# The five engines' turn plans of a two-layer hybrid decoder replaced, and one wait for the scan's carry added

**Profile.** The page is one execution under the profiler, slowest core; times in us unless marked ns, Lnnn a source line. Parts: engine busy times, 40 slices in busy tenths (PEclk is TensorE's granted clock), DMA queues, the critical chain, the costliest instruction groups (busy, mean ns, idle before and its releaser), DMA issues.

```text
span 2328.9 us, 34324 instructions; the slowest of 8 cores (2322.3 to 2328.9 us)
## 1 busy us (share of the span) xinstructions
PE 2249.8 (97%) x11543; PEld 1035.1 (44%) x11543; DVE 1305.0 (56%) x2336; ACT 950.1 (41%) x1516; POOL 376.5 (16%) x507
## 2 busy tenths in 40 slices
PE   2999999999899999999999999999999999999998
PEld 1444444444344444444444444444444444444447
DVE  6686373338766542778374337295376871284215
ACT  4345164253872741641154117433286451353112
POOL 2111301022000304000400030001300001330112
PEclk8999999999999999999999999999999999999999
DMA  8888768766644667668766677986769866458732
GB/s 255 187 169 172 155 129 186 135 119 135 147 69 85 132 128 137 126 140 184 157 132 130 138 146 156 190 197 135 131 140 218 178 156 108 71 83 180 152 60 85
DMA packets 148044, 333.82 MB, mean 143 GB/s; under 512 B 53665, under 2 KB 62241, under 8 KB 147874
## 3 DMA queue, kind: packets, MB, share of 16 engines
q0 software_dynamic: 50544, 162.19, 44.5%
q1 hardware_dynamic: 97330, 169.43, 23.4%
HBM read 454.35 MB, written 40.40 MB: 212 GB/s over the span
## 4 chain that ended last, share of the span: by engine, by line
PE 87%; DVE 6%; issue 3%; ACT 2%; DMA 2%; DVEq 0%; SPq 0%; ACTq 0%; POOLq 0%
PE ps L472 47%; PE ps L515 21%; PE ps L535 3%; PE ps L667 2%; PE ps L721 2%; PE ps L651 2%; PE ps L585 1%; PE ps L597 1%; DVE xT_sb L1542 1%; PE ps L705 1%; PE ps L841 1%; DVE Yreg L1572 1%; PE ps L573 1%; DMA ring<-ada_r 1%; PE ps L558 1%
## 5 line engine op out<-in xcount | busy, mean ns | idle before, releaser
L472 PE MATMUL ps<-HA,ring 128*128 128x512 bf16 x2752 | 603.8, 379 | 0.7 <-DVE sqt L1472 0.4
L472 PE MATMUL ps<-HB,ring 128*128 128x512 bf16 x2720 | 598.1, 380 | 5.1 <-DMA ring<-win_r 2.3
L515 PE MATMUL ps<-Ureg,ring 128*128 128x512 bf16 x2464 | 540.5, 379 | 0.0
L1458 DVE TENSOR_TENSOR Ureg<-ps,Ureg 128x512 bf16<-128x512 f32 x352 | 240.6, 686 | 412.0 <-PE ps L472 346.6
L1054 ACT ACTIVATE Ureg<-ps 128x512 bf16<-128x512 f32 x352 | 208.0, 595 | 557.7 <-PE ps L472 555.3
L472 PEld LDWEIGHTS ps<-HB,ring 128*128 128x128 bf16 x2720 | 264.2, 98 | 326.2 <-issue 16.0
L472 PEld LDWEIGHTS ps<-HA,ring 128*128 128x128 bf16 x2752 | 266.3, 98 | 320.8 <-issue 7.7
L515 PEld LDWEIGHTS ps<-Ureg,ring 128*128 128x128 bf16 x2464 | 240.6, 98 | 288.8 <-issue 0.5
L2123 POOL DMA_DIRECT2D ring<-win_r x176 | 94.2, 535 | 1059.1 <-PE ps L472 856.1
L1079 ACT ACTIVATE Yreg<-ps 128x512 f32<-128x512 f32 x112 | 66.7, 596 | 406.2 <-PE ps L515 406.2
L1651 DVE SCALAR_TENSOR_TENSOR ring<-ring,cond 128x1024 f32<-128x1024 f32 x128 | 162.7, 1271 | 97.4 <-DMA ring<-ada_r 97.4
(11 more groups left out here) (243 smaller groups left out, 1946.6 us busy)
## 6 DMA issues: line engine op xcount, KB each, us to landing
ring<-win_r POOLq DMA_DIRECT2D x176, 512.0 KB, 6.7
ring<-ada_r SPq DMA_DIRECT2D x128, 512.0 KB, 4.7
ring<-wout_r POOLq DMA_DIRECT2D x112, 352.0 KB, 5.3
Xs_scr<-xT_sb SPq DMA_DIRECT2D x24, 512.0 KB, 8.7
xT_sb<-Xs_scr SPq DMA_DIRECT2D x24, 512.0 KB, 8.6
xT_sb<-x_r SPq DMA_DIRECT2D x16, 512.0 KB, 11.7
xT_sb<-Rd_scr SPq DMA_DIRECT2D x16, 512.0 KB, 6.8
ring<-glu_r POOLq DMA_DIRECT2D x14, 512.0 KB, 6.2
```

Source lines behind the costliest of these rows:

```text
L472: i = e.matmul(PS(bank), rb(("win", s, p, m), k * 256 + which * 128), h_at(s, p, k, nn * 512), start=(k == 0), stop=(k == 7))
L515: i = e.matmul(PS(bank), rb(key, kk * 128), u_at(m, nn), start=(m == 0), stop=(m == NM - 1))
L1458: e.tensor_tensor(out=u_at(m, nn), in0=PS(bank), in1=u_at(m, nn), op=ALU.mult).then_inc(*gt(("gate", s, p, m, nn)))
```

**Old kernel.**

| what | value |
|---|---|
| time, median of 3 runs | 2334.59 us (2333.0 to 2349.88) |
| span of the profiled execution, slowest core | 2328.9 us (all cores 2322.3 to 2328.9) |
| mean granted TensorE clock, by core | 0.992 to 0.993 |
| TensorE matmuls busy | 2249.8 us, 97% |
| VectorE, ScalarE, GpSimd busy | 1305.0 us (56%), 950.1 us (41%), 376.5 us (16%) |
| chain that ended last, by engine | PE 87%, DVE 6%, issue 3%, ACT 2%, DMA 2% |

**Task.**

```python
def sublayer(x, fn, mod_k, g_pre, g_post, res_weight):
    shift, scale, gate = mod_k[:, 0, None, :], mod_k[:, 1, None, :], mod_k[:, 2, None, :]
    h = rmsnorm(x, g_pre) * (1.0 + scale) + shift
    y = rmsnorm(fn(h), g_post)
    return x + res_weight * gate * y

def swiglu(h, w_in, w_out):                     # D = 1024, D_FF = 2816
    a, b = jnp.split(h @ w_in, 2, axis=-1)
    return (jax.nn.silu(a) * b) @ w_out

def reference(x, c, ...):
    cond = jax.nn.silu(c)
    for l in range(2):
        mod = (cond @ ada_w[l] + ada_b[l]).reshape(-1, 3, 3, 1024)
        x = sublayer(x, swiglu, mod[:, 0], ..., 0.5)
        # layer 0: (causal pooling over windows 2, 4, 8, 16 || spatial gating in
        #          chunks of 128) of one projection, then a projection back
        # layer 1: projection, complex diagonal SSM (a scan over the sequence,
        #          64 groups x 64 states), gelu, then a gated projection
        x = sublayer(x, mixer, mod[:, 1], ..., 1.0)
        x = sublayer(x, swiglu, mod[:, 2], ..., 0.5)
    return x
```

**Change tried.** The words of all five plans are new; the strands and what their steps do are the same, so each engine issues the same operations in another order. Two events are added: the last VectorE operation of each scan step of the first half, which writes the carry that the second half starts from, now has a name, and SyncE's reload of `x` after the second spill waits for the last of them. The plans are cut here to the first two lines of each.

```diff
--- before.py
+++ after.py
...
     "pe": """
-d n16 d78 s4 d4 s20 d7 s d2 s d s17 d s5 d7 s4 d4 s4 n2 s16 d6 s4 d2 s2 d s2 d7 s16 d2 s d s d s d s2 d2 s3 d s16 d5 s4 d2 s d5 s3 d3 s16 d4 s d s d
-s3 d4 s2 d3 s d4 s16 d4 s2 d3 s d2 s d s3 d3 s17 d11 n2 d107 p d3 p d6 p d10 p d17 n2 d2 n d23 n2 d n d119 x4 d s d2 x18 d x2 d x4 d45 x6 d2 s x2 d s
...
+n6 d n10 d75 s d s d s4 d s2 d5 s16 d4 s6 d s d s d5 s16 d3 s2 d2 s2 d s d2 s3 n d3 n d2 s16 d3 s2 d2 s d s2 d s d3 s18 d6 s2 d2 s2 d s d s3 d3 s16
+d10 s2 d2 s2 d3 s d s2 d s d5 s16 d3 s4 d s2 d4 s2 d3 s16 d5 s2 d s4 d3 s d s d s16 d18 n d n d97 p d6 p2 d2 p d28 n2 d7 n d29 n2 d2 n d108 x3 d x2 d
...
     "act": """
-s n5 s2 n s n s n4 e3 n3 e n23 e12 s2 e2 s e s6 e2 n3 s n s e n s4 n3 s e n e n s6 n2 e2 n s3 e s4 e s e s e s3 e s2 e2 s3 e s5 e3 s5 e s2 n e3 s n s4
-n e n2 e2 n e2 n3 e n4 e n6 e5 n4 e12 n e n e n e n e n5 e n3 e n3 e n2 e n2 e2 n e n2 e2 n5 e n3 e n2 e n2 e n4 e n4 e25 x10 s x2 s2 x s4 x e s4 e
...
+e n2 s4 n s n8 e2 n4 e n22 e10 s e s e2 s3 e n s2 n2 s e s e2 s3 e s n s n s n2 e s n s2 e s n2 e s3 e s e2 s6 e s n2 e s2 n s e n e s2 e s2 e n e s7
+e3 s n e s3 e s3 e s5 e2 n2 e4 n4 e n e n6 e n e3 n2 e3 n2 e3 n e4 n e n2 e n3 e n e n4 e2 n2 e3 n e n5 e n e3 n e n e n2 e2 n5 e n2 e n2 e n e n2 e2
...
     "dve": """
-s2 m s66 m n4 m n m5 n s m9 n m5 n g10 s10 g s6 g s3 m s3 g s3 g s7 g s4 g s2 g s6 g s8 g s3 m s3 g s4 g2 s7 g s5 m s g s6 g s3 m g s2 g s3 g s2 m s3
-g s4 m s3 g s3 g s2 g m s3 g s5 m g s2 m s g s3 g m g s2 g n2 m g n4 g n g n2 g m n4 g2 n3 m g m g2 m g2 m g2 m g m g2 m g m g3 m g2 m g2 n5 g n2 m n2
...
+m s46 m s3 n s2 n s m2 s3 m5 s n m2 s m n s m s n s2 m2 n s2 n s m2 s n m s m2 s m2 s2 g7 s3 g s5 g s3 g s2 g s2 m s4 g s2 g s6 g s6 g s g s9 g m s3
+g2 s8 g s3 g s6 g s g s6 m s2 g s4 g s4 m g s5 g s g2 s5 m s2 g s g s3 m s4 g s g s8 g m s3 g s2 g s5 g m g s2 m2 n g n g2 n m n g n g n2 g n4 m g2 m
...
     "pool": """
-r2 t8 r9 a3 r a2 r2 a r2 a r6 a r a4 r7 a r a r a r a r a r a r a r a r a r a r a r a r32 a r a r a r3 a r a r a r a r a r a r a r a r a r23 a7 r a5
-r17 a r a r a r a r a r a r a r a r a r a r a r a r27 a r a r a r a r a r a r a r a r a r a r a r a r27 a r a r a r a r a r a r a r a r a r a r a r a
...
+r2 t5 r2 t2 r t r6 a r a4 r a r3 a2 r2 a r2 a r a r3 a r8 a3 r2 a2 r2 a r a4 r3 a r a r31 a r3 a r4 a3 r a r a r a r3 a3 r a r23 a r a2 r a3 r a6 r17
+a r2 a2 r a r a r a2 r a2 r2 a2 r a r29 a2 r a r3 a3 r2 a r a3 r a2 r29 a2 r a r2 a r a r a r2 a r a r a2 r a2 r31 a r a2 r a r3 a2 r3 a r2 a2 r a2 r
...
     "sp": """
-x2 s3 x24 m s6 x7 s x m s8 m s3 m s3 m s m s2 m s m s3 m s2 m s3 m s6 m16 x m x m x2 m x3 m x s3 m13 s m x4 m3 x4 m33 s m s3 m s m s2 m s2 m s m s2 m
-s m s m s2 m35 x4 m x2 m x2 m s46 x8 s2 x s x2 s3 x s x3 s x s38 x32
...
+s2 x3 s x23 s5 x m x2 s x5 s4 m s2 m s6 m s2 m s2 m s m s2 m s5 m3 s m5 s m3 s m2 s2 m3 s m s m2 x m2 x s x2 s x m2 x3 s m s2 m12 s x m x3 m3 x4 m32 s
+m s m s2 m s m2 s4 m s m s m s m s m3 s3 m31 x2 m2 s2 x2 s x2 m s2 x m x s10 m s31 x9 s x s x s2 x s x2 s x s x s39 x32
...
@@ -2076,7 +2077,7 @@
                     yield
                 if p == 0:
                     for im, op in ((0, ALU.subtract), (1, ALU.add)):
-                        tt(CST.f(o_carry + im * 128 + pairs * 4, [[1, 4]]), X.f(o_b + im * 512 + 508, [[256, 4]]), X.f(o_tmp + im * 512 + 508, [[256, 4]]), op)
+                        tt(CST.f(o_carry + im * 128 + pairs * 4, [[1, 4]]), X.f(o_b + im * 512 + 508, [[256, 4]]), X.f(o_tmp + im * 512 + 508, [[256, 4]]), op, ("carry", blk, q))
                         yield
 
             def small():
@@ -2292,6 +2293,7 @@
                     yield from spill(1, k)
                 for k in range(8):
                     w.wait_ge(q_act, ("sq", 4, 0, 0, k))
+                    w.wait_ge(vs, ("carry", 3, 1))
                     yield from reload(1, k)
                 for k in range(8):
                     w.wait_ge(vn, ("px", 4, 0, 1, k))
```

More of the change, by code:

```diff
@@ L104 @@
     "pe": """
-d n16 d78 s4 d4 s20 d7 s d2 s d s17 d s5 d7 s4 d4 s4 n2 s16 d6 s4 d2 s2 d s2 d7 s16 d2 s d s d s d s2 d2 s3 d s16 d5 s4 d2 s d5 s3 d3 s16 d4 s d s d
-s3 d4 s2 d3 s d4 s16 d4 s2 d3 s d2 s d s3 d3 s17 d11 n2 d107 p d3 p d6 p d10 p d17 n2 d2 n d23 n2 d n d119 x4 d s d2 x18 d x2 d x4 d45 x6 d2 s x2 d s
-d2 x2 d s d x2 d4 s x d x d3 s d x2 s7 d2 s d2 x3 d x d s d12 s d2 s4 d s2 p s2 d9 p s4 d p s5 d4 s d s3 d4 s4 p d10 p d5 p d2 p d n2 d2 p d n d6 p d
-p2 d p2 n p2 d p2 n p n d8 p2 d20 n2 d4 n d12 n2 d2 n d18 s d2 s d6 s4 d s4 d7 s d2 s5 d s4 d11 s d3 s2 d s3 d s4 d13 s d4 s5 d2 s4 d50 p2 d p d5 p
@@ L109 @@
[L109 to L112, removed]
@@ L113 @@
-d40 p d11 p d24 p2
+n6 d n10 d75 s d s d s4 d s2 d5 s16 d4 s6 d s d s d5 s16 d3 s2 d2 s2 d s d2 s3 n d3 n d2 s16 d3 s2 d2 s d s2 d s d3 s18 d6 s2 d2 s2 d s d s3 d3 s16
+d10 s2 d2 s2 d3 s d s2 d s d5 s16 d3 s4 d s2 d4 s2 d3 s16 d5 s2 d s4 d3 s d s d s16 d18 n d n d97 p d6 p2 d2 p d28 n2 d7 n d29 n2 d2 n d108 x3 d x2 d
+s d x d2 x3 d x4 d3 x d x2 d2 x d x d4 x2 d x d2 x d x d2 x3 d9 x d9 x d10 x3 d x2 s x d x2 d2 s d x d s x2 d x3 d s d4 s d2 s3 d s2 d s x s2 d3 x d2
+x3 d x d s d6 s d3 s2 d s3 d s p d s2 d10 s3 p s d s p s4 d4 s d s3 d p d s3 d s d14 p d5 p n2 d3 n d2 p d p d p d3 p4 d n p3 d n p2 n p d p d30 n2 d3
@@ new lines @@
+n d10 n2 d2 n d18 s d6 s d s4 d s d s3 d6 s d3 s2 d s d s d s d3 s d s2 d s d13 s d2 s d4 s6 d s d s d12 s d4 s d s d4 s2 d s d s d s2 d2 s d32 p d p
+d p d7 p d24 n2 d2 n d27 n2 d2 n d109 p d2 p d8 p d2 p d26 n2 d5 n d28 n2 d2 n d203 p d7 p2 d6 p d35 n2 d2 n d29 n2 d11 n d183 p d4 p2 d6 p d22 n2 d2
+n d24 n2 d2 n d63 s16 d9 s6 d3 s10 d6 s d3 s d5 s16 d6 s d3 s d s16 d14 s d3 s d3 s16 d3 s d s12 d7 s5 d7 s d4 s d2 s16 d4 s18 d47 s d4 s d27 s d7 s
+d14 p d3 p2 d4 p d8 p d5 n2 d3 n d4 p d p d6 p2 d p d3 p d2 n2 d n d3 p d3 p d4 p d p d14 p d2 p d2 p d p d2 p d8 n2 d n d19 n2 d2 n d14 s16 d3 s2 d
@@ L114 @@
+s4 d s2 d2 s2 d2 s2 d2 s4 d3 s2 d9 s14 d3 s2 d3 s2 d2 s12 d8 s4 d10 s d2 s d4 s9 d2 s7 d s2 d10 s3 d s13 d3 s d2 s d7 s16 d3 s2 d5 s16 d23 s d5 s d28
+s2 d113 p3 d4 p d8 n d3 n2 d n d4 n2 d3 n2 d2 n d3 n d n2 d6 n d n d3 n d3 n d17 p d p d15 p d17 p d195 p d p d44 p d9 p d41 p d14 p d32 p2
 """,
     "act": """
-s n5 s2 n s n s n4 e3 n3 e n23 e12 s2 e2 s e s6 e2 n3 s n s e n s4 n3 s e n e n s6 n2 e2 n s3 e s4 e s e s e s3 e s2 e2 s3 e s5 e3 s5 e s2 n e3 s n s4
-n e n2 e2 n e2 n3 e n4 e n6 e5 n4 e12 n e n e n e n e n5 e n3 e n3 e n2 e n2 e2 n e n2 e2 n5 e n3 e n2 e n2 e n4 e n4 e25 x10 s x2 s2 x s4 x e s4 e
@@ new lines @@
+e3 s n e s3 e s3 e s5 e2 n2 e4 n4 e n e n6 e n e3 n2 e3 n2 e3 n e4 n e n2 e n3 e n e n4 e2 n2 e3 n e n5 e n e3 n e n e n2 e2 n5 e n2 e n2 e n e n2 e2
+n5 e7 n2 e14 x5 e x3 e s x s3 x s7 x s4 e2 s8 x s x s7 e s3 e3 x4 s2 x2 e2 s3 x e x2 e x s2 e x e3 s n4 e n q e2 n e3 n3 e n q n e2 n q e n q n2 e n3
+e n q2 e q e2 q2 n q n q2 n q n q n e q2 n13 e4 n7 e5 n4 e2 n5 e n e3 n3 e n e2 n2 s n2 e2 s n3 s2 e n s2 e2 n s n2 e n9 e2 s3 n s3 n s8 e s2 e s12 e
+s e3 s e s e5 s e s e3 s e2 s e34 n e n e2 n2 e3 n4 e n4 e n e n4 e n e3 n e n2 e n2 e n e n2 e2 n e n e n3 e n4 e2 n e n e2 n e2 n e4 n e2 n2 e3 n3
@@ new lines @@
+e4 n2 e n2 e n6 e n2 e n2 e2 n e2 n e n3 e n2 e2 n6 e n4 e n2 e n6 e40 n e n e2 n4 e3 n2 e4 n5 e n2 e n4 e4 n e n e n2 e n e6 n4 e2 n e n2 e4 n e n e3
+n e5 n e3 n e n e2 n e5 n e4 n2 e4 n e n2 e2 n3 e n2 e2 n6 e2 n2 e n2 e2 n e n e n e n4 e n3 e n7 e2 n4 e n4 e25 s e s e2 s e s e4 s2 e2 s e2 s e2 s2
+e7 s2 e5 s2 e3 s e s e3 n4 e2 n q n2 e n2 q n4 e n2 e n3 q e n e q3 e n q n3 e n q2 n2 e2 q n q n e n3 e n3 q e n4 q n2 e n3 e q2 n q n e n4 e n3 e n2
+e n3 e n e n e3 n5 e n2 e3 n2 e n2 e n e n5 e n e n5 e2 n2 e4 s2 e5 s2 e5 s2 e2 s e s e4 s3 e4 s e5 s e9 s e s e3 s e6 q2 e3 q2 e q2 e q2 e2 q e2 q2 e
@@ L126 @@
+q e2 q2 e q2 n5 e n4 e n5 e n4 e n4 e2 n7 e n2 e n e n5 e n3 e6 n e n e5 n2 e42 n e n e8 n2 e7 n2 e6 n2
 """,
     "dve": """
-s2 m s66 m n4 m n m5 n s m9 n m5 n g10 s10 g s6 g s3 m s3 g s3 g s7 g s4 g s2 g s6 g s8 g s3 m s3 g s4 g2 s7 g s5 m s g s6 g s3 m g s2 g s3 g s2 m s3
-g s4 m s3 g s3 g s2 g m s3 g s5 m g s2 m s g s3 g m g s2 g n2 m g n4 g n g n2 g m n4 g2 n3 m g m g2 m g2 m g2 m g m g2 m g m g3 m g2 m g2 n5 g n2 m n2
-g n4 g n4 g n3 g n m n g n6 g n3 g n2 g m n4 g n m n2 g m g n5 g n3 g m g3 m g2 m g4 m g12 m g5 m g2 s m2 s25 m s17 m s4 m s2 m g2 m g2 m g4 s17 m s4
@@ L131 @@
[L131 to L138, removed]
@@ L139 @@
-g2 s4 g s17 g s8 g s10 g s5 g s7 g s11 g s5 g s4 g s14 g s5 g s2 g s6 g s11 g s8 g2 s7 g s8 g s4 g s13 g s6 g s4 g s9 g s9 g s5 g36 n4 g n2 g n7 g n2
-g n8 g n2 g n7 g2 n16 g3 n g n g n2 g n4 g n2 g4 n2 g n3 g4 n2 g n7 g3 n8 g38 n3 g n2 g n3 g n3 g n g n2 g n g n g n g n2 g n g n g n g n2 g2 n g n g
-n g n g2 n4
+m s46 m s3 n s2 n s m2 s3 m5 s n m2 s m n s m s n s2 m2 n s2 n s m2 s n m s m2 s m2 s2 g7 s3 g s5 g s3 g s2 g s2 m s4 g s2 g s6 g s6 g s g s9 g m s3
```

(22 more changed lines are left out.)

**Estimate beforehand.** TensorE was taken to bound the kernel, with only its 79.1 us without a matmul open to change. The sum was 2334.6 - 2 (opening) - 4 (600 to 800 us) - 4 (scattered waits) = 2324.6 us; predicted 2325, within 2300 to 2345.

**After the run.** The kernel now needs 3.0% more time.

The new turns made the kernel slower. It took 2404.6 and 2408.2 us against a median of 2335.5 us before; the ratio is 1.030, 95% interval 1.0255 to 1.0348. In its other two executions (2766.6 and 2810.9 us, the second of them the profiled one; the median of all four is 2587.4 us) the cores of one die or of both were granted 0.81 to 0.83 of TensorE's full clock, and such executions of either kernel are left out of every comparison here.

What follows compares the result with a forecast made beforehand.

Steps and rivals of the forecast that it cites:

- The bound: Whole kernel: matmuls busy 2249.8 of 2328.9 us, none removed, so only the 79.1 us without a matmul can change.
- the last 130 us: End of the kernel: one of three places where TensorE's time without a matmul lies, 8.4 us lost there.
- The opening, a gain of 2 us: Before 58 us: VectorE's first-input strand starts after 46 setup turns instead of 68, same work before last input; 2 us won.
- From 600 to 800 us, a gain of 4 us: Residual join on VectorE and ScalarE: mixer turns spread over a longer stretch may cover about 4 of 11.1 idle us.
- Scattered waits, a gain of 4 us: TensorE's scattered waits for evictions and gates, 2.5 us or less each, may give 4 us more.
- The wait for the scan's carry, 0 us: The added wait holds only reloads of x that TensorE needs later, so it costs 0 us.
- The way to the other side: A strand named too early stops TensorE's in-order queue in a join; other gains lost, about 2356 us; slower by over 1%: 0.07.

**Why the prediction of 2325 us was wrong.**

**The main cause of the measured outcome.** The new plans put a few steps at places in the in-order queues where they hold up others, above all around the scan of the second layer. Each such place costs TensorE a wait of its own and, where the wait is long, matmuls at half clock. The change took the kernel from 2335.5 us to 2404.6 and 2408.2, ratio 1.030. The losses below are medians of six cores, each for the same dense matmuls in both kernels. The first two places are of about the same size and together the larger part: with the turns of both put back, the mean span of the cores fell from 2399.6 to 2360.8 us, 38.8 of the 73.5 us that the new turns cost against 2326.1.

1. The start of the first scan, 26.4 us. SyncE's queue had two stores of the scan's input ahead of six spills of `x`, of which four were ready. SyncE stood 30.9 us, and the scan's first load went out 16.4 us later than before, counted from the same matmul of TensorE. With only the order of these SyncE turns (spills, stores and the last conditioning loads) put back, the load was 1.3 us late, the stretch lost 4.9 us, and the ratio to the kernel before went from 1.032 to 1.0245. With the last three conditioning loads alone moved out of the way, 14.8 us stayed.
2. The ends of the two scans, 12.1 and 9.5 us. TensorE's last output matmuls of the scans stood 19 and 33 dense turns later, while the gated projections that read the result began at the same turn. TensorE waited 7.2 and 9.5 us for the reloads. With the scan's turns on TensorE, ScalarE and VectorE put back, these stretches lost -0.6 and -1.0 us (ratio 1.0162 against 1.0294 without, both with the last three conditioning loads moved late).
3. The first layer's second half, 14.8 us. A conditioning load stood in SyncE's queue behind a load of the gating weights that waited 14.9 us. VectorE stopped for the tiles, the gates behind them stopped, and TensorE waited for a bank. With all but the first of these loads left out, that stretch lost 0.7 us, so the loads are the cause. That it is their place in the queue, and not their traffic or SyncE's waits for the products, is read from the trace and was not shown by a run.
4. The opening and setup lost a net 6 us and the last sub-layer 7.1 us. The causes of these two were not tested by a run.

On the first point the Trainium skill (DMA: Bandwidth & Descriptors, "Anatomy of one DMA — SWDGE (gpsimd) path") says that DMA engines do not wait on semaphores, and that such a wait happens on the issuing sequencer before dispatch. The trace agrees: no DMA that stood behind the store was issued in those 30.9 us, though four spills could have been, as they went out some 30 us earlier with the other order of that queue.

**The bound.** The prediction said that only the 79.1 us without a matmul could be won or added to. The number of matmuls did stay the same, but they took 2272.3 us instead of 2249.8: the bound left out the clock. TensorE was at full clock until its longer waits and fell to half (1.2 GHz) in them, for 10.2 us around each of the waits of 9.2 and 9.6 us and 6.8 us around each of the two of 5.8. Per core that was 60.2 us against 9.3, from 120 us on to 20 us before the end. As an estimate, matmuls at half clock lose half of the time they take, so the 51 us more would be worth 25 us, about the 22.5 us by which the busy time grew on the slowest core. (A small slip besides: of the 8.4 us that it had idle in the last 130 us, 1.1 us lie behind the end of the span.) The Trainium skill (TensorE: Matmul & The Clock Gate, "HAM oscillation — how this bites in real kernels") says that a wait for data can throttle the array again so that the work behind it starts cold; the trace agrees, with a mean clock of 0.90 from 1500 to 1600 us.

**The opening, a gain of 2 us.** The prediction held that the same work still stands ahead of the opening's last input, so that an earlier first product brings little. That was right: VectorE's first product came 6.2 us and the first dense matmul 7.6 us earlier, but the 64th, the last of the opening, only 0.8 us. (Its count of the setup turns put between the later products was off, 23 and not about 26.) What failed is that it stopped there. Between the 150th and the 400th dense matmul 7.0 us were lost, where setup steps of TensorE had new waits, one of 5.8 us for ScalarE; so the term came out as a loss of 6 us.

**From 600 to 800 us, a gain of 4 us.** It idled 11.4 us instead of 11.1. The mixer turns were spread, and nothing of the join was covered.

**Scattered waits, a gain of 4 us.** This is the step that failed most. It took the new turns as a small improvement of the waits of 2.5 us or less, and put new waits at nothing, without asking of SyncE's or VectorE's queue which step would stand ahead of which. In its place TensorE's time without a matmul grew by 57.1 us and its busy time by 22.5 us. SyncE was the engine least looked at, as TensorE waited for a DMA only 2.3 us in the old profile. The diff had the decisive words in view: `m35 x4 m x2 m x2 m s46` became `m31 x2 m2 s2 x2 s x2 m s2 x m x s10 m`.

**The wait for the scan's carry, 0 us.** It was kept in all changed kernels, and with the scan's turns put back the stretches behind it cost nothing (-0.6 and -1.0 us). It was not tried without the wait.

**The way to the other side.** The prediction also named the way by which the kernel could get slower, a step too early that stops a whole queue. The mechanism was right; it was given a small chance and the wrong size, as one stop on TensorE, 2356 us. There were six waits of 5 us or more behind the opening (9.6, 9.2, 6.0, 5.8, 5.8 and 5.0 us), with their origin on SyncE and VectorE too, and the half clock came with them.

**What to carry to other kernels.**

Read the order of the queue that issues the DMAs as closely as that of the busiest engine: a store that waits for a value must not stand ahead of spills or loads that are ready, above all where they empty or fill the place that the next stage starts from. When a wait disappears in an experiment and the time does not, look at which one has taken its place: the releaser that the trace names last (here a conditioning tile) may itself stand behind the true one. And price a new stop of TensorE with the half clock behind it, not with its length alone.

**What the runs showed of the hardware that was not expected.**

The clock falls and comes back per core and not at the same places: with one kernel and one execution, the eight cores spent between 51.2 and 64.9 us at half clock, where the kernel before spent 6.8 to 10.2 us. The spans of the cores were more uneven too: within one execution they spread over 19.0 to 29.2 us in the changed kernel (five executions), and over 6.6 to 19.6 us in the kernel before. That the half clock is what spreads them was not tested.
